# One-hot batches at one per six u steps, the choice in 28 parts, and all low halves of u on GpSimd

**Profile.** One profiled execution on the slowest core, in us unless ns is written; L12 is line 12 of the kernel. 1 busy time (PEld: TensorE's weight loads), 2 busy tenths in 40 slices (PEclk: granted clock), 3 DMA queues, 4 the chain that ended last, 5 costly groups with the idle time before them and its releaser, 6 DMA issues.

```text
span 5225.6 us, 69408 instructions
## 1 busy us (share of the span) xinstructions
PE 5059.2 (97%) x26210; PEld 4202.6 (80%) x26210; DVE 3141.1 (60%) x5589; ACT 2038.6 (39%) x3750; POOL 1314.1 (25%) x896
## 2 busy tenths in 40 slices
PE   7999999999999999999999999999999999999999
PEld 4666899787888888888876668999788888788887
DVE  2865432057887856666658654320878887566666
ACT  3344432235456442222233443322365455322222
POOL 1300233233433311111123003322434333111111
PEclk9999999999999999999999899999999999999999
DMA  7100122556777688888820001222577777888886
GB/s 271 44 26 1 46 75 69 222 210 209 260 269 266 232 288 293 290 288 292 290 84 29 26 1 56 73 69 97 186 262 245 259 273 251 287 290 290 290 290 222
DMA packets 349896, 982.02 MB, mean 188 GB/s; under 512 B 31648, under 2 KB 101408, under 8 KB 346272
## 3 DMA queue, kind: packets, MB, share of 16 engines
q1 hardware_dynamic: 216000, 553.20, 31.3%
q0 software_dynamic: 74880, 276.86, 15.7%
q10 hardware_dynamic: 58720, 148.04, 7.4%
HBM read 829.44 MB, written 148.54 MB: 187 GB/s over the span
## 4 chain that ended last, share of the span: by engine, by line
PE 84%; DVE 9%; issue 2%; ACT 2%; DMA 1%; DVEq 1%; POOL 0%; ACTq 0%; POOLq 0%; SPq 0%
PE PS L949 27%; PE PS L907 23%; PE PS L520 18%; PE PS L931 4%; PE PS L663 3%; PE PS L691 3%; DVE AR L1372 2%; PE PS L675 1%; PE PS L633 1%; PE PS L509 1%; DVE AR L1393 1%; DVE SM L1411 1%; DMA WR<-in_wq 1%; DVE AR L1450 0%; DVE AR L1461 0%
## 5 line engine op out<-in xcount | busy, mean ns | idle before, releaser
L949 PE MATMUL PS<-HB,VR 128*128 128x512 f32 x6144 | 1395.7, 390 | 6.9 <-DVE HB L1704 6.9
L949 PEld LDWEIGHTS PS<-HB,VR 128*128 128x128 f32 x6144 | 1154.8, 188 | 247.8 <-issue 7.7
L907 PE MATMUL PS<-HR,UR 128*128 128x512 f32 x4128 | 1028.7, 403 | 0.0
L520 PE MATMUL PS<-HR,UR 128*128 128x320 f32 (+1 forms) x5952 | 913.2, 312 | 16.6 <-POOL UR L1747 8.5
L520 PEld LDWEIGHTS PS<-HR,UR 128*128 128x128 f32 x5952 | 883.7, 189 | 47.4 <-issue 31.6
L907 PEld LDWEIGHTS PS<-HR,UR 128*128 128x128 f32 x4128 | 771.6, 191 | 174.9 <-issue 1.0
L1747 POOL TENSOR_TENSOR UR<-WR,UR 128x1024 fp32r<-128x1024 f32 x218 | 535.1, 2455 | 785.0 <-ACT UR L1099 512.5
L1296 ACT CAST VR<-HT 128x1024 fp32r<-128x1024 f32 x256 | 268.3, 1048 | 964.5 <-PE PS L949 962.0
L1691 DVE TENSOR_TENSOR VR<-HT,VR 128x1024 fp32r<-128x1024 f32 x256 | 313.7, 1225 | 465.8 <-ACT VR L1296 465.8
L907 PE MATMUL PS<-HR 128*128 128x512 f32 x2016 | 487.4, 394 | 0.0
L1676 DVE TENSOR_TENSOR AR<-AR,CN 128x1024 f32<-128x1024 f32 x256 | 325.1, 1270 | 221.1 <-PE PS L931 198.6
(11 more groups left out here) (220 smaller groups left out, 6230.1 us busy)
## 6 DMA issues: line engine op xcount, KB each, us to landing
WR<-in_uT SPq DMA_DIRECT2D x256, 512.0 KB, 3.6
HT<-in_vtab SPq DMA_DIRECT2D x256, 512.0 KB, 7.2
activations<-AR ACTq DMA_DIRECT2D x256, 256.0 KB, 2.9
gates_by_expert<-AR ACTq DMA_DIRECT2D x128, 512.0 KB, 5.6
HW<-activations SPq DMA_DIRECT2D x256, 256.0 KB, 3.8
WR<-gates_by_expert SPq DMA_DIRECT2D x64, 1024.0 KB, 8.2
AR<-in_ada SPq DMA_DIRECT2D x40, 1024.0 KB, 7.6
WR<-in_wgate SPq DMA_DIRECT2D x64, 640.0 KB, 3.9
```

Of the source, the lines that this page charges most:

```text
L520: last = pe.matmul(out(lo, hi), part(w, c), whole(h, c, lo, hi), start=start and i == 0, stop=stop and i == 2)
L907: last = pe.matmul(bank(n % 2), u_part(n, w)[:, c, :], HR[:, h, c, 0:LAT], start=c == 0 and i == 0, stop=c == DC - 1 and i == 2)
L949: last = pe.matmul(bank(d), VR[:, m % 4, w, P * d:P * d + P], HB[:, (m + 1) % 3, h, :], start=m == 0 and i == 0, stop=m == E1 - 1 and i == 2)
```

**Old kernel.**

| what | value |
|---|---|
| median of three runs | 5225.09 us |
| the profiled execution's own time | 5227.46 us |
| its span | 5225.6 us |
| granted TensorE clock, mean | 0.981 |
| TensorE busy | 5059.2 us (97%) |
| VectorE busy | 3141.1 us (60%) |
| ScalarE busy | 2038.6 us (39%) |
| GpSimd busy | 1314.1 us (25%) |
| bytes moved by DMA | 982.02 MB, mean 188 GB/s |

**Task.**

```python
q = (x @ wq).reshape(n, PEER_HEADS, 2, PEER_HALF)
s = jnp.einsum('nhpd,hpkd->nhpk', q, subkeys)
sv, si = lax.top_k(s, PEER_TOPK)
cand = (sv[:, :, 0, :, None] + sv[:, :, 1, None, :]).reshape(n, PEER_HEADS, 256)
cv, ci = lax.top_k(cand, PEER_TOPK)
e1 = take_along_axis(si[:, :, 0, :], ci // 16); e2 = take_along_axis(si[:, :, 1, :], ci % 16)
gates = softmax(cv)
a = gelu(einsum('cd,ckd->ck', x, u_tab[e1 * 128 + e2]))
out = einsum('ck,ckd->cd', gates * a, v_tab[e1 * 128 + e2])
```

**Change tried.** A batch now comes after every six u steps from chunk 25 on, without chunks free of batches between tiles. The turn of a tile's choice is placed twelve steps ahead of its first batch. The choice is cut into 28 parts: the context's choice and the first tile's are made before the batches, and the choice of tile t + 1 between the batches of tile t, one part behind each. Eight dots come before the batches, then one beside most of them, ten behind them. The turned choice has two buffers. VectorE makes the low halves of chunks 0 and 1 alone, GpSimd all others, with the requests for gathered rows between them.

```diff
-AHEAD, BESIDE = 11, 16
-PER_TILE = AHEAD + BESIDE
+LEAD, PACE = 25, 6
+PARTS = 28
+TURN_AT = [(LEAD * DC if t == 0 else LEAD * DC + PACE * BATCHES * t) - 2 * PACE for t in range(LTILES)]
+WITHOUT_DOT = (21, 22, 23, 25, 26, 27)
+EARLY_DOTS = 8
+def step_of(g):
+    return LEAD * DC + PACE * g
+DOTS_OF = []
+for g in range(PICKS):
+    left = PICKS - EARLY_DOTS - sum(DOTS_OF)
+    DOTS_OF.append(0 if g < PICKS - BATCHES and g % BATCHES in WITHOUT_DOT else min(1, left))
+DOT_AT = [(10 + k // 2) * DC for k in range(EARLY_DOTS)] + [step_of(g) for g in range(PICKS) for _ in range(DOTS_OF[g])]
+DOT_AT += [step_of(PICKS - 1)] * (PICKS - len(DOT_AT))
...
-        EWT = p_.take(3, P)
+        EWT = p_.take(2, 3, P)
...
-        WINDOWS = [AHEAD * (t > 0) + PER_TILE * max(t - 1, 0) for t in range(TILES)]
-        by_pool = [n for n0 in WINDOWS for n in range(n0 + 2, n0 + AHEAD + 2)]
-        by_dve = [n for n in range(E1) if n not in by_pool]
+        by_dve = [0, 1]
+        by_pool = [n for n in range(E1) if n not in by_dve]
...
+                for n in range(E1):
+                    for c in range(DC):
+                        at = n * DC + c
+                        if at in TURN_AT:
+                            turn_choice(TURN_AT.index(at))
+                        g, between = divmod(at - LEAD * DC, PACE)
+                        if 0 <= g < PICKS and between == 0:
+                            spread(g)
+                        u_step(n, c)
...
+                            if 0 <= g < PICKS and between == 0:
+                                if g + 1 < PICKS:
+                                    weigh_one_hots(g + 1)
+                                copy_gates(g)
+                                t, m = divmod(g, BATCHES)
+                                if t + 2 < TILES and m == 22:
+                                    exp_of_choice(t + 2)
...
+                def choose_part(i, ew, part):
+                    dve.drain()
...
+                for part in range(PARTS):
+                    choose_part(0, EWC, part)
...
+                dots = iter(range(PICKS))
+                for _ in range(4):
+                    dot(next(dots))
+                for part in range(PARTS):
+                    choose_part(1, EW, part)
+                    if part % 6 == 5:
+                        dot(next(dots))
+                dve.nop().then_inc(picked, 1)
+                for g in range(PICKS):
+                    t, m = divmod(g, BATCHES)
+                    one_hots(g)
+                    for _ in range(DOTS_OF[g]):
+                        dot(next(dots))
+                    if t + 2 < TILES and 1 <= m <= PARTS:
+                        choose_part(t + 2, EW, m - 1)
+                        if m == PARTS:
+                            dve.nop().then_inc(picked, 1)
+                for k in dots:
+                    dot(k)
...
+                rows = iter(range(PICKS))
+                asked = 0
+                for n in range(2, E1):
+                    low_u(n)
+                    if n == 11:
+                        next_scores(1)
+                        for _ in range(4):
+                            dotted_rows(next(rows))
+                            asked += 1
+                    while n > 11 and asked < PICKS and DOT_AT[asked - 4] // DC + 2 <= n:
+                        dotted_rows(next(rows))
+                        asked += 1
+                    for t in range(LTILES - 1):
+                        ready = LEAD if t == 0 else step_of(BATCHES * (t - 1) + PARTS) // DC + 2
+                        if n == ready:
+                            next_scores(t + 2)
+                for k in rows:
+                    dotted_rows(k)
```

More of the change, by code:

```diff
@@ L124 @@
 LTILES = LAT // P
-AFTER = E1 - AHEAD - LTILES * PER_TILE
 PIECES = 8
-assert AFTER >= 2 and PICKS == LTILES * BATCHES and BATCHES == 2 * BESIDE
+assert PICKS == LTILES * BATCHES
+PARTS = 28
[10 more added lines that the diff above has]
+DOT_AT += [step_of(PICKS - 1)] * (PICKS - len(DOT_AT))
+assert step_of(PICKS - 1) < (E1 - 6) * DC
 def build(nc, xT, csT, consts, trig, vecs, ada, wfm, wv, wdq, wkv, wgate, wout, wq, subk, uT, urows, vtab,
@@ L270, in build @@
         V1, I1, I1F = p_.take(SUB, TOPK), p_.take(SUB, TOPK), p_.take(SUB, TOPK)
-        CV, CI, CM, CE = p_.take(PH, TOPK), p_.take(PH, TOPK), p_.take(PH, TOPK), p_.take(PH, TOPK)
+        CV, CI, CM = p_.take(PH, TOPK), p_.take(PH, TOPK), p_.take(PH, TOPK)
+        CE = CM
         STEP, CB, CAF, CBF = p_.take(PH, TOPK), p_.take(PH, TOPK), p_.take(PH, TOPK), p_.take(PH, TOPK)
         EW = p_.take(3, P)
-        EWT = p_.take(3, P)
+        EWT = p_.take(2, 3, P)
         CSUM, CRC = p_.take(PH), p_.take(PH)
-        EWC, IDX, DOT, CW = p_.take(3, P), p_.take(PICKS), p_.take(PICKS), p_.take(PICKS)
+        EWC, IDX, DOT = p_.take(3, P), p_.take(PICKS), p_.take(PICKS)
+        CW = DOT
         p_ = Arena(AR, SUB * TOK + 3 * SUB * PK, AF)
@@ L895, in _, with u_step @@
                         last.then_inc(sc_ready, 1)
-                def u_chunk(n, first=0, end=DC):
-                    if first == 0:
+                def u_step(n, c):
+                    if c == 0:
                         u_low_made(pe, l, n)
@@ L904, in u_chunk, with turn_choice @@
                             pe.wait_ge(ge_done, l * E1 + n - 1)
[L905 to L909, removed]
-                        last.then_inc(u_used, 1)
[L912 to L917, removed]
+                    for i, (w, h) in enumerate(((0, 0), (0, 1), (1, 0))):
+                        last = pe.matmul(bank(n % 2), u_part(n, w)[:, c, :], HR[:, h, c, 0:LAT],
+                                         start=c == 0 and i == 0, stop=c == DC - 1 and i == 2)
+                    if c == DC - 1:
+                        last.then_inc(u_used, 1)
+                def turn_choice(t):
                     pe.wait_ge(picked, l * TILES + t + 2)
@@ L921, in _, with spread @@
                     last.then_inc(tr_ready, 1)
[L922 to L936, removed]
+                def spread(g):
+                    pe.wait_ge(hot_ready, l * PICKS + g + 1)
+                    if g == 0:
+                        pe.wait_ge(s_evac, 2 * TILES * (l + 1))
+                    if g >= 2:
+                        pe.wait_ge(g_evac, l * PICKS + g - 1)
+                    for k in range(4):
+                        last = pe.matmul(bank(2 + g % 2)[:, P * k:P * k + P], HOT[:, g % 2, 1, k, :], HOT[:, g % 2, 0, k, :],
+                                         start=True, stop=True)
+                    last.then_inc(gmm_done, 1)
+                for n in range(E1):
[7 more added lines that the diff above has]
+                        u_step(n, c)
                 for m in range(E1):
@@ L1222, in gelu, with store_gates, weigh_one_hots, copy_turned @@
                     act.dma_start(act_rows[n], AS[:, n % 2, :]).then_inc(a_out[n % 2], 16)
-                def store_gates(t, h, j):
-                    act.wait_ge(g_evac, l * PICKS + BATCHES * t + BATCHES // 2 * (h + 1))
+                def store_gates(q, j):
+                    act.wait_ge(g_evac, l * PICKS + BATCHES // 2 * (q + 1))
                     rows = slice(E1 // PIECES * j, E1 // PIECES * (j + 1))
-                    act.dma_start(gates[2 * t + h, :, rows, :], GB[:, h, rows, :]).then_inc(gd_out[h], 16)
-                def weigh_one_hots(t, m):
-                    act.wait_ge(hot_made, l * PICKS + BATCHES * t + m + 1)
+                    act.dma_start(gates[q, :, rows, :], GB[:, q % 2, rows, :]).then_inc(gd_out[q % 2], 16)
+                def weigh_one_hots(g):
+                    t, m = divmod(g, BATCHES)
+                    act.wait_ge(hot_made, l * PICKS + g + 1)
                     for k in range(4):
-                        last = nc.scalar.activation(HOT[:, m % 2, 0, k, :], HOT[:, m % 2, 0, k, :], ACT.Identity,
-                                                    scale=EWT[:, 2, 4 * m + k:4 * m + k + 1])
+                        last = nc.scalar.activation(HOT[:, g % 2, 0, k, :], HOT[:, g % 2, 0, k, :], ACT.Identity,
+                                                    scale=EWT[:, t % 2, 2, 4 * m + k:4 * m + k + 1])
                     last.then_inc(hot_ready, 1)
+                def copy_turned(t):
+                    act.wait_ge(tr_ready, l * LTILES + t + 1)
+                    nc.scalar.copy(EWT[:, t % 2].rearrange("p a b -> p (a b)"), PF[:, 2048:2048 + 3 * P]).then_inc(ewt_ready, 1)
+                def copy_gates(g):
+                    q, m = divmod(g, BATCHES // 2)
+                    act.wait_ge(gmm_done, l * PICKS + g + 1)
+                    if m == 0 and q >= 2:
+                        act.wait_ge(gd_out[q % 2], 16 * PIECES * (l * LTILES + q // 2))
+                    nc.scalar.copy(GB[:, q % 2, :, 4 * m:4 * m + 4], bank(2 + g % 2).rearrange("p (t e) -> p e t", t=4)).then_inc(g_evac, 1)
+                    if q >= 1 and m % 2 == 0:
+                        store_gates(q - 1, m // 2)
```

(199 more changed lines are left out.)

**Estimate beforehand.** The prediction took TensorE to bound the u stage: about 41 us of waits and slower clock won back in both layers, less some 8 us, with GpSimd's hold-ups fitting VectorE's slack, gave 5192 us, range 5172 to 5238.

**After the run.** Run time went up by 0.86%.

| | before | after |
|---|---|---|
| median | 5225.21 us (4 runs, 5221.78 to 5228.23) | 5270.65 us (4 runs, 5266.07 to 5273.68) |
| profiled execution: span, mean granted clock | 5225.6 us, 0.981 | 5264.3 us, 0.979 |

The ratio is 1.0086, with a 95% interval of 1.0069 to 1.0104: the change makes the kernel slower by about 45 us. In the lines of after, L923 is the u matmul, L932 the turn of a choice, L943 the one-hot matmul, L1697 the making of one-hots, L1686 a dot, L1788 a low half on GpSimd, L1857 a request for gathered rows and L968 the v matmul.

A forecast was written before the change was run, and what follows sets the result against it.

The forecast's parts named there:

- In the u stage only waits can be removed: TensorE, u stage: 15.6 us idle plus 5 us of slower clock per layer, about 41 us in both, all removable.
- The price lies with VectorE: Beside the batches, VectorE has 125 us of work in a tile's 159 us, slack 34 us, for GpSimd's hold-ups.
- An operation of GpSimd holds VectorE up: Beside the batches, half the time of GpSimd's 24 low halves per tile, 29 us, falls on VectorE, which fits.
- The strongest way to the other side: Beside the batches, 44 us falls on VectorE, overrunning 10 us in three tiles per layer, 60 us; slower: 0.23.
- The first turn, behind eight early dots, may still wait: First turn of the u stage: its wait, or batches delayed by heavy choice parts, costs some 8 us of 41.

**Why the prediction was wrong.**

The prediction was 5192 us, 33 us under before; the kernel took 5270.65 us, 45 us over before. In what follows a low half is the part of a chunk of u that TensorE needs beside its high half, a dot is VectorE's product with one gathered row of u, a choice is VectorE's pick of a tile's experts, and the turn is its transpose on TensorE. The main cause of the slowdown is an order of issue on GpSimd. The change lets GpSimd make nearly all low halves of u and puts the requests for gathered rows between them in one program. The rows have four buffers, and each request waits for the dot on VectorE that frees its buffer. Dots 4 to 7 were placed inside a choice on VectorE that lasts some 50 us, while GpSimd's order counts on them at chunks 12 and 13. So GpSimd stood still with the low halves of chunks 15 and 16 behind it in its program, and TensorE waited 12.66 and 18.91 us for them in the first layer, 11.99 and 19.90 us in the second. Moving those four requests behind the low half of chunk 24, and nothing else, took the kernel from 5270.65 to 5205.81 us, from 45 us slower than before to 21 us faster.

Point by point, the prediction's step first:

- *In the u stage only waits can be removed; 31.2 us of them, and about 10 us of slower clock, lie on the path of both layers.* Right. All of these waits went. With the four requests moved, and the last six of all spread in pairs among later low halves, the kernel took 5188.0 us, 38.7 us under the 5226.69 us of before measured beside it. In the profiled execution, the fastest of its four, the time from the first to the last u matmul fell by 23.7 and 23.3 us in the two layers, where 20.6 us each had been reckoned.
- *The price lies with VectorE.* This is the step that failed. GpSimd's part was priced only by what its operations take from VectorE: 24 low halves a tile of 2.43 us. What GpSimd itself waits for between them was left out, and so the 25 chunks ahead of the first batch got no price but a late first turn, though the diff shows it: the request for row k waits for dot k - 4, and dots 4 to 7 are placed in the choice. Measured, this term was 74.8 us of TensorE's idle time in both layers, 63.5 us of it from those four requests. Low halves had stood on GpSimd before as well, but the dots that its requests waited for ran beside the batches, one a batch, and never inside a choice.
- *An operation of GpSimd holds VectorE up.* Right in mechanism, but over-sized and without weight. A one-hot operation that met one took 2.82 us, the mean rose from 1270 to 1615 ns, 11 us in the 32 one-hots of a tile, and yet no one-hot matmul waited: from 1306 to 1700 us TensorE was busy without a gap. VectorE was busy for 83% of that time, where the prediction's 125 us a tile and 29 us of being held up came to 97% of 159 us.
- *The strongest way to the other side is that VectorE overruns, with 5244 us.* The outcome lay on that side, at 5270.65 us, by another mechanism. VectorE's load showed up once: with dots 4 to 7 put ahead of the choice, which also ends the long waits, the first turn waited 7.1 us in each layer, and the kernel took 5218.28 us.
- *The first turn, behind eight early dots, may still wait.* As the change places them, four of the eight ahead of the choice and four inside it, they delayed not the turn but, through the requests behind them, the u chunks ahead of it.

The last dots, which the prediction doesn't name, do the same on a small scale: seven requests in front of the low half of chunk 123 held TensorE up for 4.5 us in each layer. Spreading six of them in pairs took the kernel from 5205.81 to 5188.0 us; some 4 of these 17.8 us belong to another wait, ahead of chunk 12 in the second layer, which was absent there although the edit doesn't touch that place.

The clock adds to each wait: after 12.66 and 18.91 us of idle time a chunk of the first layer took 8.40 instead of 5.63 us, 2.8 us more (7.42 us after the two waits of the second), as some of its matmuls ran at a granted clock of 0.50, 1.2 GHz. The Trainium skill, "Trainium Architecture — The Big Picture", section "What this means for kernel authors", says that the engine runs at 1.2 or 2.4 GHz depending on recent activity; the rows agree.

**What to carry to other kernels.**

When work that the critical engine needs is moved to another engine, list everything in that engine's program ahead of it, and follow each wait there to the moment when a third engine meets it (here TensorE needs GpSimd's low half, and GpSimd waits for VectorE's dot); busy time (33% for GpSimd here) says nothing of that. A request that waits for a consumer belongs behind the compute that has a deadline, or the consumer belongs where the request's order expects it; here the first gave 5205.81 us and the second 5218.28 us, against 5270.65. Two lists that describe the same order on two engines, such as where a dot is made and where its successor is asked for, must be compared with measured times: here dots 4 to 7 began 14 to 43 us after the start on TensorE of the chunk that GpSimd's list gives them, 12 or 13 (1158.7 and 1164.3 us).

**What the runs showed of the hardware.**

An indirect request for rows of u held GpSimd for 0.93 us at its least, but for means of 1.41 to 1.63 us in its three groups while the batches ran (1235 to 1860 us of after); in the kernel before, the three groups had 0.94 to 1.64 us (1090 to 1860 us). What makes some of them longer isn't shown; it cost nothing here. The time between a request and its landing was 6.9 to 9.2 us in the median of its groups from 1147 to 1160 us, right behind a 1 MB load of scores on the same queue, and VectorE stood idle 9.1 us for the first of them ahead of the choice.
